# Products without a reader in TensorE's waits, and four w_o residues on VectorE

### What does this kernel compute?

```python
proj = hp @ w_in[l]
dn_o, conv_new, S_new = deltanet_mixer(proj, zero_conv, zero_S, ...)     # gated delta rule in chunks
sw_o, k_rows, v_rows = swa_prompt(proj, bias_prompt, prompt_key_valid, swa_sinks[l])   # windowed attention
hp = post_sublayers(hp, jnp.concatenate([dn_o, sw_o], axis=-1), w_o[l], ...)

def post_sublayers(h, mix, w_o, ln1_g, ln1_b, w_ff1, w_ff2, ln2_g, ln2_b):
    h = layer_norm(DEEP_ALPHA * h + mix @ w_o, ln1_g, ln1_b)
    f = jnp.square(jax.nn.relu(h @ w_ff1)) @ w_ff2
    return layer_norm(DEEP_ALPHA * h + f, ln2_g, ln2_b)
```

### What was edited?

TensorE gets products whose results nothing reads: 18 ahead of the first stage's last solve, 2 and 6 behind it; 4 and 14 in the second stage's first tile, 16 and 3 at its end; 24 of 260 columns at the third stage's start. Of the eight residues of w_o, the first four are computed by VectorE, between its work on the first tile's states and the first bias pass; GpSimd keeps the other four. The waits on them are split accordingly.

```diff
@@ keys_stage, tensor
+        def idle_products(n):
+            for _ in range(n):
+                pe.matmul(heads4(one2), ident_r[:, :], per_head(future_r[:, :], 4), start=True, stop=True)
...
             if last:
+                idle_products(18)
                 last_solve()
+                idle_products(2)
                 last_update()
+                idle_products(6)
@@ own_stage, sync: load_wo
-                sp.wait_ge(s["wo_lo_done"], i - STAGES + 1)
+                sp.wait_ge(s["wo_lo_first"], i - STAGES + 1)
@@ own_stage, tensor: output_product
-                    pe.wait_ge(s["wo_lo_done"], 4)
+                    pe.wait_ge(s["wo_lo_first"], 4)
...
-                    pe.wait_ge(s["wo_lo_done"], KT)
+                    pe.wait_ge(s["wo_lo_done"], KT - 4)
@@ own_stage, tensor
+        def idle_products(n, bank):
+            for _ in range(n):
+                pe.matmul(bank[:, :], wo_hi[:, ORDER[0], 0:P], wo_hi[:, ORDER[0], 0:512], start=True, stop=True)
...
         turn_values(0)
+        pe.wait_ge(s["qk_scaled"], 1)
+        pe.wait_ge(s["wo_hi_done"], 1)
+        idle_products(4, prod[1])
         output_update(0)
         queries(1)
+        idle_products(14, prod[1])
         turn_probs(0, 0)
...
         output_product(2, 1, DELTA)
+        idle_products(16, one)
         pe.wait_ge(s["const_in"], 32)
         turn_h1(2, 0)
         turn_h1(2, 1)
+        idle_products(3, one)
@@ own_stage, vector
+        def split_wo(i):
+            dve.wait_ge(s["wo_hi_done"], i + 1)
+            dve.tensor_tensor(wo_low(ORDER[i]), staging[i % STAGES], wo_hi[:, ORDER[i], :].bitcast(F32), ALU.subtract).then_inc(s["wo_lo_first"], 1)
...
         scaled_states(0)
+        for i in range(4):
+            split_wo(i)
         biased(0)
@@ own_stage, gpsimd
-        for i in range(KT):
+        for i in range(4, KT):
             split_wo(i)
@@ mlp_stage, tensor
+        for _ in range(24):
+            pe.matmul(banks[3][:, 0:MLP_WIDTH], t_hi[:, 0, 0:P], t_hi[:, 0, :], start=True, stop=True)
         pick_rows()
```

More of the change, by code:

```diff
@@ L1736, in own_stage @@
     names = """const_in gain_in q_in1 q_in2 att_in1 att_in2 z_in res_in wo_in7
-    consts_set masks_set wo_hi_done wo_lo_done
+    consts_set masks_set wo_hi_done wo_lo_first wo_lo_done
     qk_full q_turned qs_full v_turned scores_full s_biased soft_steps probs_done sink_exp soft_end qk_scaled qs_scaled
@@ L2189, in norm_rows @@
                 dve.wait_ge(s["gain_in"], 32)
-                dve.wait_ge(s["wo_lo_done"], KT)
+                dve.wait_ge(s["wo_lo_done"], KT - 4)
             for half in range(2):
```

### What does the profiler show before the change?

One profiled execution on the slowest core, in us unless ns is written; L12 is line 12 of the kernel. 1 busy time (PEld: TensorE's weight loads), 2 busy tenths in 40 slices (PEclk: granted clock), 3 DMA queues, 4 the chain that ended last, 5 costly groups with the idle time before them and its releaser, 6 DMA issues. The chain is left out here.

```text
span 914.1 us, 19411 instructions; the slowest of 8 cores (894.7 to 914.1 us)
## 1 busy us (share of the span) xinstructions
PE 788.8 (86%) x7102; PEld 706.2 (77%) x7102; DVE 603.0 (66%) x1332; ACT 465.4 (51%) x1301; POOL 387.8 (42%) x970
## 2 busy tenths in 40 slices
PE   0487888999999999998899999579995999999994
PEld 0477777778888888887778888558763899999994
DVE  5686677768878877876767756355544566654555
ACT  2575854765566667656556452064331555543331
POOL 0540246776777877777767866571000000000000
PEclk9997999999999999999999999766997899999997
DMA  6525545543543433346535355660011855555521
GB/s 172 199 66 117 117 97 124 123 84 88 119 118 85 114 89 100 86 103 147 148 87 172 107 162 140 215 185 13 1 35 52 298 184 182 181 186 175 182 93 47
DMA packets 129832, 114.19 MB, mean 125 GB/s; under 512 B 69293, under 2 KB 111957, under 8 KB 129738
## 3 DMA queue, kind: packets, MB, share of 16 engines
q1 hardware_dynamic: 110154, 110.60, 42.3%
q10 hardware_dynamic: 19584, 2.36, 1.8%
HBM read 93.28 MB, written 21.48 MB: 126 GB/s over the span
## 5 line engine op out<-in xcount | busy, mean ns | idle before, releaser
L1677 POOL TENSOR_TENSOR a_lane_t<-a_lane_a,a_lane_n 128x60 f32<-128x60 f32 (+21 forms) x474 | 167.6, 354 | 134.0 <-DVE a_lane_n L1205 61.9
L175 PE MATMUL a_product<-a_h_hi,a_w_hi 128*128 128x384 f32 (+4 forms) x544 | 195.1, 359 | 4.6 <-ACT a_row L1432 2.8
L1679 POOL TENSOR_TENSOR a_lane_n<-a_lane_n,a_lane_t 128x60 f32<-128x60 f32 (+21 forms) x474 | 172.1, 363 | 37.2
L176 PE MATMUL a_product<-a_h_lo,a_w_hi 128*128 128x384 f32 (+4 forms) x544 | 177.8, 327 | 0.0
L177 PE MATMUL a_product<-a_h_hi,a_w_lo 128*128 128x384 f32 (+4 forms) x544 | 177.7, 327 | 0.0
L2589 DVE TENSOR_TENSOR c_w_lo<-c_raw,c_w_hi 128x1024 fp32r<-128x1024 f32 x64 | 78.5, 1226 | 63.4 <-ACT c_w_hi L2534 63.4
L175 PEld LDWEIGHTS a_product<-a_h_hi,a_w_hi 128*128 128x128 f32 x544 | 107.2, 197 | 14.4 <-ACT a_row L1432 3.5
L176 PEld LDWEIGHTS a_product<-a_h_lo,a_w_hi 128*128 128x128 f32 x544 | 107.5, 198 | 0.0
L177 PEld LDWEIGHTS a_product<-a_h_hi,a_w_lo 128*128 128x128 f32 x544 | 107.1, 197 | 0.0
L1070 DVE SCALAR_TENSOR_TENSOR a_row<-a_pre,a_taps,a_row 128x384 f32<-128x384 f32 (+2 forms) x156 | 94.2, 606 | 5.2 <-ACT a_row L1432 0.9
L2534 ACT ACTIVATE c_w_hi<-c_raw 128x1024 fp32r<-128x1024 f32 x64 | 67.5, 1054 | 44.1 <-PE c_product L177 39.5
(11 more groups left out here) (281 smaller groups left out, 1688.1 us busy)
## 6 DMA issues: line engine op xcount, KB each, us to landing
c_raw<-in_w_ff SPq DMA_DIRECT2D x64, 512.0 KB, 3.6
a_lane_a<-scratch_at_lanes SPq DMA_DIRECT2D x72, 128.0 KB, 3.3
a_x<-in_x SPq DMA_DIRECT2D x16, 512.0 KB, 4.9
a_own_landed<-in_w_own SPq DMA_DIRECT2D x10, 512.0 KB, 6.1
a_raw<-in_w_kv SPq DMA_DIRECT2D x9, 512.0 KB, 8.1
k_kc<-scratch_proj SPq DMA_DIRECT2D x18, 256.0 KB, 4.0
a_vc<-scratch_proj SPq DMA_DIRECT2D x18, 256.0 KB, 3.9
scratch_proj<-a_row SPq DMA_DIRECT2D x8, 576.0 KB, 4.1
```

What stands on the lines that cost most here:

```text
L175: pe.matmul(out, w_hi, x_hi, start=first, stop=False)
L176: pe.matmul(out, w_hi, x_lo, start=False, stop=False)
L1677: pool.tensor_tensor(term, left, right, ALU.mult).then_inc(s["lane_steps"], 1)
L1679: pool.tensor_tensor(here, here, term, ALU.add).then_inc(s["lane_steps"], 1)
```

### How fast was the old version?

| | us |
|---|---|
| median of 3 runs | 914.3 (912.59 to 916.01) |
| profiled execution, its own time | 916.14 |
| its span on the slowest core (core 7) | 914.1 |
| spans of the 8 cores | 894.7 to 914.1 |
| TensorE busy | 788.8 (86%) |
| VectorE busy | 603.0 (66%) |
| ScalarE busy | 465.4 (51%) |
| GpSimd busy | 387.8 (42%) |

### What happened to the run time?

Run time stayed within half a per cent, down by 0.34%.

| | before | the change |
|---|---|---|
| median | 915.1 us (22 runs) | 912.0 us (22 runs) |
| ratio of the two | | 0.9966, 95% interval 0.9949 to 0.9982 |
| profiled execution, its own time | 916.14 us | 909.81 us |
| span on its slowest core | 914.1 us (core 7) | 908.0 us (core 6) |
| spans of the 8 cores | 894.7 to 914.1 us | 898.7 to 908.0 us |

The change is 0.34% faster. These ratios leave out the runs in which one die was slowed; the medians of the table are over all runs.

A forecast was written before the change was run, and what follows sets the result against it. No engine full from 581 to 718 us; TensorE, often at clock 0.50, with its VectorE and ScalarE handoffs sets the order. Terms: -9.9 to the first output product, -4.6 at the far end, -14.5, less 2 allowance: 902 us (897 to 908).

The forecast's parts named there:

- the 2 us taken off: Whole kernel: allowance deducted from the 14.5 us gain for waits in which the clock falls all the same.
- 0.5 counted for the rest: Second stage, up to the first output product: -0.5 us beside the terms for attention, scores and exponentials.
- four residues of w_o fit into VectorE's wait for the first scores: Second stage's first tile: splits moved into that wait, both 8-column operations shrink, exponentials start earlier; -3.2 us.
- its strongest way to be wrong: Added products at low clock outlast waits, VectorE's splits queue behind GpSimd's, delaying first bias pass; 5 us lost, 919; slower 0.03.
- The step on the small operation: VectorE's 8-column operation, 2.38 us during GpSimd's w_o splits, 0.16 later, shrinks with half moved; within the -3.2 us.
- The first stage's end: Last two product groups of the first stage lose 1.7 us, six added products give back 0.8: -0.9 us.
- The attention and second scores: Second stage: attention products at the high clock -3.4 us, score products ahead of VectorE's second bias pass -1.9 us.
- The far end: Second stage's end, third's start: L1987 -0.9, row pick halves but waits for weights -1.3, first third-stage products -2.4: -4.6 us.

### Why was the prediction wrong?

The forecast was 902 us (897 to 908) from 914.3 us: 1.35% faster. Measured were 912.0 us against 915.1, a ratio of 0.9966 (0.9949 to 0.9982). The direction was right and the idle products did what they were put in for, but most terms of the sum were too large. In the profiles, by the mean of the 8 cores, the stretch from the last state update of the prompt to the end became 4.1 us shorter instead of 14.5 (12.5 with the 2 us taken off). Of the 10.4 us between 14.5 and 4.1, 5.4 are missing in the second stage up to the first product with w_o: 2.6 ahead of the attention, 2.3 from there, and 0.5 counted for the rest.

**Main cause of the measured outcome.** The gain is the clock's, and it stayed small because the four splits on VectorE take back what the faster scores gave, because the idle products overran waits that were shorter than counted, and because the clock fell in more places than allowed for. With the 14 idle products ahead of the turned probabilities removed, the 32 attention products went back from 3.8 to 7.1 us on seven of eight cores and the kernel to 1.0002 (0.9944 to 1.0060) of the time before. That interval also holds the 0.9966 of the change, but the mean span of a core tells more: 907.2 us without the 14, 908.5 us before, and 903.6 and 903.4 us for two kernels that keep the 14 (one has all residues on GpSimd, the other fewer of the remaining idle products), all on one chip, each with a standard error of 0.3 to 0.7 us. And with the four residues moved and no idle product at all the ratio was 0.9982 (0.9916 to 1.0048), and the span 908.9 us (standard error 2.1): the move brought nothing that shows.

**The step that failed: four residues of w_o fit into VectorE's wait for the first scores, so that the exponentials start earlier.** The sum had counted -3.2 us there; at the attention, the next point, the change brought 1.5 us on cores at the full clock and 0.6 us in the mean. The wait was read from the trace of before, at the low clock, where it lasts 5.0 us (from 4.4 to 9.4 us after the stage's first product). At the full clock the scores are ready at 5.0 us and VectorE is free at 3.1 us: 2.0 us remain. The four splits take 6.8 us: three of them 1.2 us each, and the fourth 3.38 us, since it meets GpSimd's first split. So the bias pass starts at 9.8 us, where it had been at 9.6 us with the slow clock. With all residues back on GpSimd and the idle products kept it starts at 5.2 us, the exponentials at 9.5 or 11.8 us instead of 14.5, and the attention at 22.8 to 24.4 us on seven of eight cores (25.0 to 28.7 in the change, 26.8 before). The 14 products, counted to outlast the exponentials by about 1 us, end 3.6 us behind them (22.1 against 18.5 us on the slowest core). Most of that costs nothing, since VectorE's states for the second half of the turned probabilities are ready at 21.5 us only: with the 14 left out the attention started 0.4 us earlier. The forecast had named the splits' queueing as part of its strongest way to be wrong, and kept it out of the sum. With three splits on VectorE instead of four the bias pass would come at about 6.5 us, an estimate from the end of the third split that no run tested.

**The step on the small operation.** It said that VectorE's 8-column operation would fall from 2.38 us because half of GpSimd's splits are gone. It did (0.15 us, with one at 1.27 ahead of it), but this is paid for with 4.7 us between the scores and the bias pass. The move alone, with no idle product, started the exponentials at 16.9 us against 16.4 before.

The Trainium skill, page "SBUF — State Buffer", section "SBUF: two separate sides", says that VectorE and GpSimd share a pair of ports as an exclusive lock for a whole instruction, and that a VectorE operation with two inputs in SBUF takes part in it. The trace agrees: VectorE's splits take 1.22 us until GpSimd begins and 3.38 us when one meets GpSimd's (1.1 us of it behind the end of GpSimd's), and the 2.38 us of an operation on 8 columns are one GpSimd split of 2.33 us (16.33 us for 7) waited for.

**The first stage's end, forecast at -0.9 us, measured at +1.1.** The solve and the update behind it did lose 0.5 us each in the mean, 1.0 together where 1.7 were counted (1.91 to 1.07 and 1.60 to 0.96 make 1.5, and some cores of before had the full clock there already). But the solve starts 5.2 us or more after the last state update begins, when the 18 products are through (5.6 in the mean); before it was 1.5 to 7.2 us, 4.3 in the mean. The 5.89 us wait of the slowest core had been taken for that of all cores. With 9 products it was 4.0 us.

**The attention and second scores, -3.4 and -1.9.** The mechanism held: 7.09 to 3.8 us, and 14.2 to 11.2 us from the attention's start to w_o in the mean, 3.0 less where 5.3 were counted. But two of the eight cores before had the full clock on part of this stretch already, and in the change three cores need 39 to 42 us to w_o instead of 35.7: two have the full clock on only part of the attention products (4.9 us), and two start the whole stretch at the low clock (one core is in both groups). The 42.3 us of core 7, from which the sum started, were 41.0 in the mean.

**The far end, -4.6 us.** It brought -0.8 (to the third stage's first product) and -1.6 (from there to the first with w_ff2). The first third-stage products no longer run at the low clock, as forecast. But the three idle products behind the pick of the sample rows ran at the low clock (1.65 us for 3) and ended 1.1 us after VectorE's last work on the slowest core, and the next stage began only 0.7 us behind them. With them taken away the third stage's own row pick came 9.6 us after the start of that pick instead of 10.3, which is what it was before the change.

**The allowance of 2 us for waits in which the clock falls all the same** was too small. In the change TensorE waits on six cores 2.1 us for ScalarE's copy of the values and 1.1 to 2.3 us for the bias pass, and on the other two 3.1 us for the bias pass. The clock is low for 7 to 10 us on every core between the scores and the turned probabilities, and the 14 products take 4.5 to 5.4 us instead of 3.2.

**What stays open.** The two comparisons of the same kernel gave 0.9966 and 0.9908; the traces show 4.1 us less behind the first stage in one and 5.6 us in the other, both against the one profile of before, and the rest of the difference is not explained. In the profiles the distance from w_o to the pick of the sample rows is 0.8 us longer in the change; why was not tried. And with the residues back on GpSimd and 5 idle products instead of 14 the stretch to w_o was another 2.3 us shorter, but the mean core span did not move (897.2 against 897.3 us), so that no run here shows that putting the residues back makes the whole kernel faster.

### What carries over to other kernels?

Read a wait on every core before filling it, not on the slowest one alone: the filling costs its overrun on each core whose wait is shorter (1.3 us in the mean for the 18 products). Then weigh the overrun against what the clock is worth behind it: the 14 products outlast their wait too, and without them 32 products took 7.1 us instead of 3.8. When an engine upstream becomes faster, look again at every idle stretch downstream in which other work is put: the slot in front of the bias pass was 5.0 us long with the scores at half the clock and 2.0 us at the full one. Work moved from GpSimd to VectorE waits where it meets GpSimd's remaining work, if both read two tensors in SBUF: a split took 1.22 us until GpSimd's began and 3.38 us beside them. Ask which of the moved pieces come before that point.

### What did the runs show of the hardware?

Bringing TensorE a few idle products does not carry the clock over the waits behind them: 4 products of 1.2 us, then a wait of 2.1 us, and the clock was at 0.50 for some 10 us on six cores of the change. On the other two (3 and 7) real products of 1.97 us and a wait of 3.1 us stood behind the four, and it was at 0.50 for 7 us. The point at which it falls is not the same on all cores: on two of eight (cores 3 and 7 again) it fell before or during the six products at the first stage's end, which took 2.93 and 2.65 us instead of 1.65 us, and the score products behind ran for 3.79 us instead of 2.00. The Trainium skill, page "TensorE: Matmul & The Clock Gate", section "What's actually happening", says that one kernel has different numbers of products at the low clock from run to run. The traces agree: in another profiled execution of the same kernel it was core 6 alone whose six products took 2.93 us. Within one execution the cores take between 35.5 and 42.0 us from the second stage's first product to w_o.

The distances from the second stage's first product are nearly discrete over all kernels and cores: 5.2, 9.3, 9.6, 9.8 or 13.3 us to the bias pass, 9.5, 11.8, 14.5, 16.4 or 16.9 us to the exponentials. Where the traces were followed, each value was one combination of clock and of who waits for whom between VectorE and GpSimd. Such distances tell kernels apart at 0.5 us, where the whole time (intervals of 0.3 to 1.6% in these experiments) does not.
